# RWKV recurrence: powers and partial inverses as compact 32x32 blocks

## What was changed

Each product of the powers and partial inverses works on the diagonal 32x32 blocks alone, which hold two 16-blocks each. D2, D2T, D4, D4T, P0, P2 and DT become tiles of 128 partitions by 8 pairs by 32 columns. A product becomes 32 matmuls of 32 rows by 32 columns, whose four blocks of a pair lie at partitions 0, 32, 64 and 96, and fills half a bank. Where DT is a factor (x1 and q), a product is 32 matmuls with K = 32, M = 32 and N = 64. The transposed correction is written in two banks, one for each half of its columns, and copied out in two copies. GpSimd begins the inverse with four operations on 32 partitions, each waited for, where it had two on 64.

```diff
-        MT, Md, Mo, P0 = (chunk_parts(nm, early + PART_B * z) for z, nm in enumerate(("MT", "Md", "Mo", "P0")))
...
+
+        def block_parts(name, address):
+
+            return at(name, [128, PAIRS, BLOCK], F32, address)
+
+        Md, Mo = (chunk_parts(nm, early + PART_B * z) for z, nm in ((1, "Md"), (2, "Mo")))
+        D4T, D4, P0 = (block_parts(nm, early + PART_B * z) for z, nm in ((0, "D4T"), (1, "D4"), (3, "P0")))
         N1, N2, N3, IQT = (chunk_parts(nm, late + PART_B * z) for z, nm in enumerate(("N1", "N2", "N3", "IQT")))
+        D2, D2T, P2 = (block_parts(nm, late + PART_B * z) for z, nm in enumerate(("D2", "D2T", "P2")))
...
-        RH, X1, DT, Z0, Z1 = (chunk_parts(nm, over + PART_B * z) for z, nm in enumerate(("RH", "X1", "DT", "Z0", "Z1")))
+        RH, X1, Z0, Z1 = (chunk_parts(nm, over + PART_B * z) for z, nm in ((0, "RH"), (1, "X1"), (3, "Z0"), (4, "Z1")))
+        DT = block_parts("DT", over + PART_B * 2)
...
             PE_ORDER += [("u2", d)] if c else [(nm, e) for nm in PREP[:4]]
             PE_ORDER += [("p8", c)]
             PE_ORDER += [("u3", d)] if c else [(nm, e) for nm in PREP[4:]]
-            PE_ORDER += [("qT", c), ("q", c) if last else ("m", e)]
+            PE_ORDER += [("qT0", c), ("qT1", c), ("q", c) if last else ("m", e)]
             PE_ORDER += [("z", d), ("y", d)] if c else []
             PE_ORDER += [(nm, e) for nm in PREP] if c and not last else []
...
         def bank(name, c):
 
             return bank_of(name, c)[:, :].rearrange("p (q n) -> p q n", q=PAIRS)
+
+        def block_bank(name, c):
+
+            return bank_of(name, c)[:, 0:PAIRS * BLOCK].rearrange("p (q n) -> p q n", q=PAIRS)
+
+        BLOCKS = [(g // 2, g % 2, slice(BLOCK * g, BLOCK * g + BLOCK), slice(BLOCK * (g % 2), BLOCK * (g % 2) + BLOCK)) for g in range(4)]
 
         def taken(eng, name, c):
 
...
                         taken(pool, "p8", c - 1)
-                    for e in range(2):
-                        r_ = slice(64 * e, 64 * e + 64)
-                        pool.tensor_tensor(P0[r_, :, :], JJ[c % 2][r_, e, :, 0:64], over_pairs("eye")[r_, :, :], ALU.add).then_inc(p0_done, 1)
+                    for g, (e, _, r_, c_) in enumerate(BLOCKS):
+                        pool.tensor_tensor(P0[r_, :, :], JJ[c % 2][r_, e, :, c_], over_pairs("eye")[r_, :, c_], ALU.add).then_inc(p0_done, 1)
+                        pool.wait_ge(p0_done, 4 * c + g + 1)
...
 
+                def blocks_of(name, c, lhs, rhs):
+
+                    out = bank_free(name, c)
+                    for q in range(PAIRS):
+                        for e, _, r_, c_ in BLOCKS:
+                            last = pe.matmul(out[r_, BLOCK * q:BLOCK * q + BLOCK], lhs(e, r_, c_, q), rhs(e, r_, c_, q), start=True, stop=True,
+                                             skip_group_check=True)
+                    last.then_inc(rec_pe, 1)
+
+                def blocks(name, c, lhs, rhs):
+
+                    blocks_of(name, c, lambda e, r_, c_, q: lhs[r_, q, :], lambda e, r_, c_, q: rhs[r_, q, :])
+
+                def inverse_on(name, c, rhs):
+
+                    out = bank_free(name, c)
+                    for q in range(PAIRS):
+                        for _, _, r_, _ in BLOCKS:
+                            last = pe.matmul(out[r_, col(q)], DT[r_, q, :], rhs[r_, q, :], start=True, stop=True, skip_group_check=True)
+                    last.then_inc(rec_pe, 1)
+
+                def correction_turned(c):
+
+                    out = [bank_free(f"qT{b}", c) for b in range(2)]
+                    for q in range(PAIRS):
+                        for e, r_ in enumerate(HALF):
+                            for b in range(2):
+                                k_ = slice(64 * e + BLOCK * b, 64 * e + BLOCK * b + BLOCK)
+                                last = pe.matmul(out[b][r_, BLOCK * q:BLOCK * q + BLOCK], Mo[k_, q, :], DT[k_, q, :],
+                                                 start=True, stop=True, skip_group_check=True)
+                                if q == PAIRS - 1 and e == 1:
+                                    last.then_inc(rec_pe, 1)
+
                 def turn_heads(name, c, src):
                     out = bank_free(name, c)
...
                 def squares_of(c):
                     pe.wait_ge(md_done, c + 1)
                     taken(pe, "J3", c)
-                    turned = lambda e, r_, q: JJ[c % 2][r_, e, q, 0:64]
-                    plain_ = lambda e, r_, q: Md[r_, q, :]
-                    heads_of("m2", c, turned, plain_)
-                    heads_of("m2T", c, plain_, turned)
+                    turned = lambda e, r_, c_, q: JJ[c % 2][r_, e, q, c_]
+                    plain_ = lambda e, r_, c_, q: Md[r_, q, c_]
+                    blocks_of("m2", c, turned, plain_)
+                    blocks_of("m2T", c, plain_, turned)
 
                 def joint(c):
...
                     taken(pe, "rhs", c)
-                    heads("x1", c, DT, RH)
...
                     squares_of(c)
                     taken(pe, "m2", c)
-                    pe.wait_ge(p0_done, 2 * c + 2)
-                    heads("p2", c, N1, P0)
+                    pe.wait_ge(p0_done, 4 * c + 4)
+                    blocks("p2", c, D2, P0)
                     if d > 0:
                         rows_turn(d - 1)
                     taken(pe, "m2T", c)
-                    heads("m4", c, N2, N1)
+                    blocks("m4", c, D2T, D2)
                     if c:
                         step_x1(d)
-                    heads("m4T", c, N1, N2)
+                    blocks("m4T", c, D2, D2T)
                     taken(pe, "p2", c)
                     taken(pe, "m4", c)
-                    heads("p4", c, Md, N3)
+                    blocks("p4", c, D4, P2)
                     if c:
                         step_u("u1", d)
                     taken(pe, "m4T", c)
-                    heads("m8", c, MT, Md)
+                    blocks("m8", c, D4T, D4)
                     if c:
                         step_u("u2", d)
                     else:
                         joint(1)
                     taken(pe, "p4", c)
                     taken(pe, "m8", c)
-                    heads("p8", c, N1, P0)
+                    blocks("p8", c, D2, P0)
                     if c:
                         rows_begun(d)
                         step_u("u3", d)
                     else:
                         turns(1)
                     taken(pe, "p8", c)
-                    heads("qT", c, Mo, DT)
+                    correction_turned(c)
                     if last:
-                        heads("q", c, DT, Mo)
+                        inverse_on("q", c, Mo)
                     else:
                         key_products(c + 1)
...
 
+                def evac_blocks(name, c, dst):
+                    act.wait_ge(rec_pe, PE_AT[name, c])
+                    act.copy(dst[:, :, :], block_bank(name, c)).then_inc(rec_act, 1)
+
                 def y_squares(c):
                     taken(act, "y", c)
...
-                    evac("m2", c, N1)
-                    evac("m2T", c, N2)
-                    evac("m4", c, Md)
+                    evac_blocks("m2", c, D2)
+                    evac_blocks("m2T", c, D2T)
+                    evac_blocks("m4", c, D4)
                     if c:
                         evac("x1", d, X1)
-                    evac("m4T", c, MT)
+                    evac_blocks("m4T", c, D4T)
                     if not c:
                         for m in range(5, KD):
                             gate_scale(m)
-                    evac("m8", c, N1)
+                    evac_blocks("m8", c, D2)
                     if not c:
                         turned_parts(1)
-                    evac("qT", c, N2 if last else TQ[c % 2])
+                    for b in range(2):
+                        evac_blocks(f"qT{b}", c, (N2 if last else TQ[c % 2])[:, :, BLOCK * b:BLOCK * b + BLOCK])
...
+                def added_blocks(name, c, dst, old):
+                    dve.wait_ge(rec_pe, PE_AT[name, c])
+                    done(dve.tensor_tensor(dst[:, :, :], block_bank(name, c), old[:, :, :], ALU.add))
...
-                    dve.wait_ge(p0_done, 2 * c + 2)
-                    added("p2", c, N3, P0)
+                    dve.wait_ge(p0_done, 4 * c + 4)
+                    added_blocks("p2", c, P2, P0)
...
-                    added("p4", c, P0, N3)
...
-                    added("p8", c, DT, P0)
```

More of the change, by code:

```diff
@@ L376, in build @@
         early, late = raw_at + SLOT_B * OUT0, raw_at + SLOT_B * (1 - OUT0)
-        MT, Md, Mo, P0 = (chunk_parts(nm, early + PART_B * z) for z, nm in enumerate(("MT", "Md", "Mo", "P0")))
+        BLOCK = 32
+        def block_parts(name, address):
+            return at(name, [128, PAIRS, BLOCK], F32, address)
+        Md, Mo = (chunk_parts(nm, early + PART_B * z) for z, nm in ((1, "Md"), (2, "Mo")))
+        D4T, D4, P0 = (block_parts(nm, early + PART_B * z) for z, nm in ((0, "D4T"), (1, "D4"), (3, "P0")))
```

(11 more changed lines are left out.)

## The computation

```python
def _wkv7_scan(S0, r, decay, k, v, a_vec, b_vec):
    def step(S, inp):
        rt, wt, kt, vt, at, bt = inp
        sa = jnp.einsum('bhij,bhj->bhi', S, at)
        S = S * wt[:, :, None, :] + sa[..., None] * bt[:, :, None, :] + vt[..., None] * kt[:, :, None, :]
        return S, jnp.einsum('bhij,bhj->bhi', S, rt)
    xs = tuple(jnp.moveaxis(t, 1, 0) for t in (r, decay, k, v, a_vec, b_vec))
    S, ys = lax.scan(step, S0, xs)
    return jnp.moveaxis(ys, 0, 1), S
```

## Baseline

| | |
|---|---|
| time, median of 3 (us) | 1671.02 |
| profiled execution's span (us) | 1671.1 |
| TensorE matmul busy (us, share of the span) | 1597.7, 96% |
| TensorE weight load busy | 1521.9, 91% |
| VectorE busy | 1136.3, 68% |
| ScalarE busy | 848.2, 51% |
| GpSimd busy | 722.7, 43% |
| share of the chain that ended last: TensorE | 79% |
| of it line 1385, the products by heads | 4% |

### Its profile

The page is one execution under the profiler, slowest core; times in us unless marked ns, Lnnn a source line. Parts: engine busy times, 40 slices in busy tenths (PEclk is TensorE's granted clock), DMA queues, the critical chain, the costliest instruction groups (busy, mean ns, idle before and its releaser), DMA issues.

```text
span 1671.1 us, 36269 instructions
## 1 busy us (share of the span) xinstructions
PE 1597.7 (96%) x13605; PEld 1521.9 (91%) x13605; DVE 1136.3 (68%) x2010; ACT 848.2 (51%) x1589; POOL 722.7 (43%) x778
## 2 busy tenths in 40 slices
PE   5989999998988999999999998999999999999998
PEld 5869999995788999999999877999999878999997
DVE  4877777636487566677764766777764797777743
ACT  4465665434653433455643475555643455655633
POOL 6754666200046211466621451466621764566600
PEclk9999999999999999999999999999999999999999
DMA  7324556453230003555545421555545512555453
GB/s 234 92 71 128 151 151 168 124 152 94 96 108 26 10 4 109 145 147 147 139 135 170 144 81 52 140 147 147 141 135 164 162 53 84 157 146 147 133 145 104
DMA packets 331755, 203.94 MB, mean 122 GB/s; under 512 B 7753, under 2 KB 327385, under 8 KB 331521
## 3 DMA queue, kind: packets, MB, share of 16 engines
q1 hardware_dynamic: 329136, 195.45, 40.6%
q0 software_dynamic: 1776, 5.60, 1.0%
q10 hardware_dynamic: 736, 1.41, 0.2%
HBM read 198.95 MB, written 3.39 MB: 121 GB/s over the span
## 4 chain that ended last, share of the span: by engine, by line
PE 79%; DVE 8%; ACT 4%; POOL 4%; issue 4%; DMA 0%; SPq 0%; DVEq 0%; POOLq 0%; ACTq 0%
PE bank L950 22%; PE bank L951 22%; PE bank L952 22%; PE bank L1385 4%; DVE lo L2276 2%; ACT hi L1731 2%; POOL lo L664 1%; PE bank L962 1%; PE bank L1599 1%; PE bank L1296 1%; DVE SC L2465 1%; POOL ssq L653 1%; POOL qsin L684 1%; PE bank L1004 1%; PE bank L1324 1%
## 5 line engine op out<-in xcount | busy, mean ns | idle before, releaser
L950 PE MATMUL bank<-XH,hi 128*128 128x320 f32 (+1 forms) x1912 | 601.2, 314 | 16.3 <-DVE lo L2306 9.0
L2276 DVE TENSOR_TENSOR lo<-raw,hi 128x2048 fp32r<-128x2048 f32 (+2 forms) x195 | 416.4, 2136 | 276.7 <-ACT hi L1731 276.7
L951 PE MATMUL bank<-XL,hi 128*128 128x320 f32 (+1 forms) x1912 | 592.6, 310 | 0.0
L952 PE MATMUL bank<-XH,lo 128*128 128x320 f32 (+1 forms) x1912 | 592.5, 310 | 0.0
L1731 ACT ACTIVATE hi<-raw 128x2048 fp32r<-128x2048 f32 (+2 forms) x203 | 355.7, 1752 | 70.6 <-PE bank L952 64.0
L950 PEld LDWEIGHTS bank<-XH,hi 128*128 128x128 f32 (+1 forms) x1912 | 360.6, 189 | 28.0 <-DVE lo L2306 9.0
L951 PEld LDWEIGHTS bank<-XL,hi 128*128 128x128 f32 (+1 forms) x1912 | 360.6, 189 | 1.3
L952 PEld LDWEIGHTS bank<-XH,lo 128*128 128x128 f32 (+1 forms) x1912 | 360.4, 189 | 0.0
L711 POOL TENSOR_TENSOR upad<-upad,rstd 128x128 f32<-128x128 f32 (+1 forms) x176 | 167.7, 973 | 199.7 <-ACT upad L1839 199.7
L950 PE MATMUL bank<-GH,hi 128*128 128x322 f32 x704 | 220.1, 313 | 1.8 <-DVE lo L2276 1.8
L951 PE MATMUL bank<-GL,hi 128*128 128x322 f32 x704 | 218.7, 311 | 0.0
(11 more groups left out here) (388 smaller groups left out, 2265.3 us busy)
## 6 DMA issues: line engine op xcount, KB each, us to landing
raw<-in_f_w_up SPq DMA_DIRECT2D x176, 512.0 KB, 5.0
raw<-in_f_w_down SPq DMA_DIRECT2D x64, 704.0 KB, 4.6
raw<-in_a_w_in SPq DMA_DIRECT2D x13, 1024.0 KB, 5.5
raw<-in_b_w_rkv SPq DMA_DIRECT2D x12, 1024.0 KB, 5.2
raw<-in_a_w_out SPq DMA_DIRECT2D x8, 1024.0 KB, 5.2
raw<-in_b_w_out SPq DMA_DIRECT2D x4, 1024.0 KB, 5.5
raw<-in_c_w_out SPq DMA_DIRECT2D x4, 1024.0 KB, 5.2
raw<-in_c_w_uq SPq DMA_DIRECT2D x3, 1024.0 KB, 5.1
```

Source lines behind the costliest of these rows:

```text
L950: pe.matmul(out, a, xh(k), start=(start and k == 0), stop=False)
L951: pe.matmul(out, a, xl(k), start=False, stop=False)
L952: last = pe.matmul(out, b, xh(k), start=False, stop=(stop and k == kt - 1))
L2276: dve.tensor_tensor(lo[n % 2][:, 0:w_], raw[n % 2][:, 0:w_], hi[n % 2][:, 0:w_].bitcast(F32), ALU.subtract).then_inc(w_lo, 1)
```

## Expected

The prediction took TensorE, paced by streaming rather than issue, to bound the recurrence. Saving 17 us on products, less 6 for shape changes and 4 for new waits, gave 7 us less: 1664 us, range 1653 to 1688.

## Measured

Run time went up by 2.5%.

The changed kernel takes 1714.97 us (median of 6 runs) against 1671.66 us; the ratio is 1.0248, 95% interval 1.0234 to 1.0261: about 41 us slower. One of the six runs took 1788.26 us at a mean granted clock of 0.85, where the others have 0.97; it is left out of the ratio, and the median of the other five is 1713.74 us. The forecast was 1664 us with a range to 1688. The profiled execution has a span of 1710.5 us, beside 1671.1 before.

What follows compares the result with a forecast made beforehand.

Steps and rivals of the forecast that it cites:

- what bounds the stage: Recurrence, about 531 to 650 us: TensorE sets its pace, busy 21.84 of 22.00 us in one chunk.
- nothing outside the stage would be touched: Outside the recurrence of about 531 to 650 us: nothing else of the 1671 us is touched.
- four tiles work at once: Nine changed products per chunk: four tiles in place of two at once, 0.55 us estimated per product against 0.93.
- if four run at once and issue keeps up: Condition for the changed products: each then takes 0.47 us, estimated as 0.55.
- streaming, not issue, sets the pace: TensorE's products before: columns streamed seem to set the time, 29 ns per instruction, 59 ns with twice the columns.
- The rule behind the rows: TensorE's products: an instruction of twice the columns takes twice the time, 0.93 us against 1.89 for 32 instructions.
- The other side: Products in the recurrence: each instruction costs 29 ns to issue, 46 us more, partly hidden, about 1712 us; chance of slower 0.33.
- Half that price: Milder case of the issue cost: at half of 29 ns per instruction only shape changes remain, near 1675 us.
- Savings of 17 us: Changed products of the recurrence: 0.38 us saved on each, x 9 x 5 = 17 us.
- changes of shape: Products of different tile shapes alternate some twelve times a chunk, about 0.1 us each: 6 us lost.
- new waits: Shorter products cover less of the evacuations between them, which shrink but keep some fixed part: 4 us given back.
- about even: GpSimd's start of the inverse: four operations of a quarter block in place of two halves cost about the same.

Runs made afterwards that it cites:

- the bursts: Kernel before plus four bursts of 384 dummy matmuls (32x32 and 64x64 tiles, 32 and 64 columns each) ahead of the first joint product: 1760.21 us, one run, against 1673.93.

## Review

### Why the prediction was wrong

The main cause of the measured outcome is the supply of TensorE's instructions. They come in blocks of 256, and in bursts of 32x32 matmuls that wait for nothing the next 256 start no sooner than 3.45 us after the last, with 32 or 64 columns and at full or half clock. The change adds 3,264 of them (1,632 matmuls and as many weight loads), 12.75 blocks. With the tiles, their order and their copies kept and the number of instructions put back to that of before (each small product issued as 32 instructions with twice the columns in place of 64, so that every second pair of heads is multiplied by its neighbour's weights), the kernel took 1673.6 us against 1673.9 before the change. The change as made took 1715 against 1671.7.

The size comes in two parts. Supply alone would have filled 40 x 3.54 = 142 us of the changed recurrence, 24 more than the 118 of before, whose 29 blocks need only 103 and so left slack. The other 14 us are stretches that take longer per block than supply does, half-clocked ones among them. So the added blocks times 3.5 us, 12.75 x 3.5 = 45 us, come close to the 41 measured partly by chance.

- **Right before the change, not after it: what bounds the stage.** TensorE set the pace of the recurrence before (busy 21.84 of 22.00 us in a chunk). After the change it idles 35 of 159 us, and the supply of its instructions sets the pace in the dense stretches. That nothing outside the stage would be touched held: 38 of the 39.4 us between the profiled executions lie in it.
- **Right for eight of nine products: four tiles work at once.** A product was put at 0.55 us against 0.93. The eight of 32x32 tiles take 0.57 to 0.68 us where nothing stops them, and 0.43 to 0.46 us when issued as 16 matmuls of 128 columns. The ninth, the transposed correction, keeps weights 64 wide and takes 1.06 us: it gains nothing and costs 5 x 0.51 = 2.5 us more than the sum put in.
- **The step that failed: "if four run at once and issue keeps up".** It was drawn from a product of 64 columns at 29 ns per matmul and one of 128 columns, with wider weights, at 59 ns: streaming, not issue, sets the pace. Those rows show only that instructions keep up with one pair, matmul and load, per 29 ns, which is 3.74 us for a block of 256. The changed product wants a pair per 9 ns, a block per 1.2 us, and no row before had asked for that. The price of a block, 3.5 us or 27 ns per pair, was missing from the sum. The rule behind the rows was wrong below 64 columns too: 64x64 tiles with 32 columns still take 29.2 ns each (with 128, 54.5 ns), and the kernel before with its products split that way took 1727.8 us.
- **The other side was named, with the wrong mechanism.** "Each instruction costs 29 ns whatever its size" gave 1712 us, close to the 1715 measured, but the range ended at 1688 and the chance of slower was 0.33. The engine starts a small matmul every 9 ns; the time is lost in stops of 0.4 to 2.4 us, most of them 126 to 128 matmuls after the last (29.1 us of "issue" idle time), and at the half clock that was granted in 51 of the 159 us. It should have had the larger chance: the only pace for one pair that the profile showed was 29 ns, and any cost per instruction near it makes the change a loss. (Half that price was said to leave only the shape changes, near 1675 us; with its own 6 us for them the sum is 1677.)
- **The rest of the sum came out near in total.** Savings of 17 us less 6 for changes of shape and 4 for new waits gave 7 us. With the same small tiles issued as 16 instructions per product (so that four pairs of heads share one pair's weights) the kernel takes 1664.4 us, 8.4 less than before. That doesn't prove each term: its products are faster than the 0.55 us put in. Waits of TensorE for other engines' results rose in it from 2.8 to 5.9 us, 3 us more where 4 were put. A product gives way after 0.43 to 0.46 us to its like and after 0.55 us to another shape, which fits 0.1 us a change. VectorE's additions fell from 692 to 424 ns and ScalarE's copies from 585 to 372 ns. GpSimd's start went from 2 x 1264 to 4 x 717 ns, 0.3 us more per chunk and hardly "about even", but it waits long for its turn anyway.
- **How much is clock.** In the changed recurrence the granted clock is at its lower level, 1.2 GHz, for 51 us: the mean over the stage is 0.84, and a product of 64x64 tiles then takes 1.90 us for 0.93. Before the change, and with half the instructions, it was full throughout the recurrence. Its share wasn't measured apart. Instruction packets start 3.88 us apart on average in the changed recurrence (533.8 to 688.9 us, 40 intervals) against 3.54 us in the bursts, so about 40 x 0.34 = 14 us of its 155 us come from half-clocked and long products together (17 us against the shortest period, 3.45 us). What makes the clock fall isn't shown: five of the six falls came within 2 us after an "issue" stop and the sixth after a wait of 1.9 us for VectorE, but with 64x64 products split into matmuls of 32 columns it fell for 24 us (541.5 to 565.4) in a recurrence with under 2 us of such stops.

The Trainium skill, "Runtime: NRT & Kernel Launch", section "Instruction fetch mechanics", states that each engine's instruction memory is a FIFO refilled in 16 KiB blocks of 256 instructions, and that crossing such a boundary costs one DMA tail bump, "mostly hidden". This case's trace agrees on the block (packets of 16,384 bytes, stops 128 matmuls apart). It doesn't agree that the cost is hidden where a block is used up in less than 3.5 us: there up to 2.4 us per block were exposed, and the measurement decides. Before the change, where 128 matmuls of 64x64 tiles took 3.74 us, it was mostly hidden (3.3 us of "issue" in 119).

The Trainium skill, "TensorE: Matmul & The Clock Gate", section "Back-to-back issue gap", gives about 60 cycles for any matmul of 1 to 64 columns, an issue floor of about 25 ns. The bursts agree that a 64x64 tile gains nothing from 64 to 32 columns (29.2 ns both, somewhat above that figure). They don't show that floor as one for the whole engine: four 32x32 tiles start a matmul every 9 ns.

### What to carry to other kernels

Before cutting matmuls into smaller tiles, count instructions, not only columns: divide TensorE's matmuls plus weight loads of the stage by 256 and multiply by 3.5 us; where that comes near the stage's time, more and shorter instructions lose, however well the tiles run at once. The product is a least time, not a forecast: here it gives 144 us for a stage that took 157. A float32 matmul counts as two of each here. Idle time put down to "issue" in the middle of a product, every 128 matmuls, is the mark of it. In this kernel small tiles gained only when one instruction kept enough columns: 32x32 tiles cost 41 us with 32 columns per instruction, nothing with 64, and gained 8 us with 128 (the latter two with weights shared between pairs, which this recurrence can't use as it stands).

### What the runs showed of the hardware that was not expected

- The shortest period of instruction supply to TensorE seen in the bursts is 3.45 us per 256 instructions, the same at both clock levels and at 32 or 64 columns. The packet itself takes about 0.97 us, and from 531 to 622 us of the execution with the bursts DMA moves nothing but 25 such packets, so contention with other transfers isn't the reason.
- No store of instructions builds up: in the changed kernel the stops begin at matmuls 130, 258, 395 and 522 of the recurrence, though the first two instruction packets there lie 7.8 us apart (533.8 and 541.7 us), time enough for one between them. Why more isn't fetched ahead stays open.
- A matmul of a 64x64 tile takes 29.2 ns at 64 columns and at 32. Whether its weight load of 64 columns sets that was not tried. The transposed correction points that way: with 32 rows, 32 columns and weights 64 wide its matmuls start 16.6 ns apart on four tiles, 66 ns for one tile, where in the bursts those with weights 32 wide start 8.6 ns apart, 34 ns for one tile.
